# A two-layer hybrid backbone: convolution groups by seven products, norm squares added by GpSimd, modulation columns by transposes

**Profile.** One profiled execution on the slowest core, in us unless ns is written; L12 is line 12 of the kernel. 1 busy time (PEld: TensorE's weight loads), 2 busy tenths in 40 slices (PEclk: granted clock), 3 DMA queues, 4 the chain that ended last, 5 costly groups with the idle time before them and its releaser, 6 DMA issues.

```text
span 1955.7 us, 32367 instructions
## 1 busy us (share of the span) xinstructions
PE 1888.6 (97%) x13388; PEld 1344.3 (69%) x13388; DVE 984.7 (50%) x2002; ACT 580.8 (30%) x1340; POOL 102.8 (5%) x102
## 2 busy tenths in 40 slices
PE   6999999999999999999999999999989998999997
PEld 2444677776664448888888874445666666889997
DVE  2551576202782043445532365556857777056764
ACT  4121223522551021111100041224355777022210
POOL 0000231000000000000000000001211111000000
PEclk9999999999999999999999999999989999999999
DMA  7433101133301212222222231212224201344442
GB/s 293 172 123 135 73 22 44 65 151 124 137 3 43 97 63 76 92 90 90 86 76 81 70 124 65 79 65 73 87 88 174 88 2 66 115 144 165 159 163 97
DMA packets 28016, 193.71 MB, mean 99 GB/s; under 512 B 3004, under 2 KB 4285, under 8 KB 5854
## 3 DMA queue, kind: packets, MB, share of 16 engines
q1 hardware_dynamic: 27826, 191.51, 27.0%
q10 hardware_dynamic: 44, 0.14, 0.0%
HBM read 190.59 MB, written 1.05 MB: 98 GB/s over the span
## 4 chain that ended last, share of the span: by engine, by line
PE 89%; DVE 5%; ACT 3%; issue 1%; DMA 1%; POOL 0%; SPq 0%; ACTq 0%; DVEq 0%; POOLq 0%
PE psum L815 88%; DVE ws_sb L2320 2%; DVE gl_tmp_sb L2320 1%; ACT ws_sb L1777 1%; ACT arena_sb L1777 1%; DMA arena_sb<-w 1%; DVE ws_sb L2323 1%; ACT wide_sb L1777 0%; PE psum L1074 0%; DVE xT_sb L2323 0%; PE psum L1223 0%; ACT const_sb L1777 0%; PE psum L1234 0%; DVE ws_sb L2800 0%; DVE ws_sb L2801 0%
## 5 line engine op out<-in xcount | busy, mean ns | idle before, releaser
L815 PE MATMUL psum<-hT_sb,ring_sb 128*128 128x512 f32 (+3 forms) x1600 | 487.6, 456 | 1.1 <-ACT hT_sb L1777 1.1
L815 PEld LDWEIGHTS psum<-hT_sb,ring_sb 128*128 128x128 f32 (+1 forms) x1600 | 277.3, 189 | 194.3 <-issue 178.4
L1777 ACT ACTIVATE ws_sb<-psum 128x256 f32<-128x256 f32 (+5 forms) x373 | 164.6, 443 | 786.8 <-PE psum L815 775.5
L815 PE MATMUL psum<-arena_sb,ws_sb 128*128 128x256 f32 (+3 forms) x2064 | 345.1, 319 | 1.7 <-DVE hT_sb L2320 0.9
L815 PEld LDWEIGHTS psum<-arena_sb,ws_sb 128*128 128x128 f32 (+1 forms) x2064 | 289.7, 182 | 37.2 <-issue 12.7
L815 PE MATMUL psum<-arena_sb,ring_sb 128*128 128x256 f32 (+2 forms) x1200 | 293.9, 397 | 3.1 <-ACT arena_sb L1777 1.7
L815 PEld LDWEIGHTS psum<-arena_sb,ring_sb 128*128 128x128 f32 x1200 | 205.0, 192 | 83.5 <-issue 61.7
L815 PE MATMUL psum<-ring_sb,hT_sb 128*128 128x256 f32 (+3 forms) x1248 | 240.6, 372 | 0.1
L815 PEld LDWEIGHTS psum<-ring_sb,hT_sb 128*128 128x128 f32 (+1 forms) x1248 | 194.1, 176 | 52.9 <-issue 21.2
L2320 DVE TENSOR_TENSOR ws_sb<-ws_sb,psum 128x256 f32<-128x256 f32 (+2 forms) x218 | 87.6, 408 | 131.4 <-ACT ws_sb L1777 71.4
L2320 DVE TENSOR_TENSOR ws_sb<-ring_sb 128x512 f32<-128x512 f32 x132 | 89.2, 676 | 84.0 <-PE psum L815 80.0
(11 more groups left out here) (191 smaller groups left out, 1869.7 us busy)
## 6 DMA issues: line engine op xcount, KB each, us to landing
ring_sb<-w SPq DMA_DIRECT2D x146, 1024.0 KB, 4.8
hT_sb<-w SPq DMA_DIRECT2D x16, 1024.0 KB, 4.8
arena_sb<-w SPq DMA_DIRECT2D x8, 1024.0 KB, 19.0
ring_sb<-w SPq DMA_DIRECT2D x8, 768.0 KB, 4.0
xT_sb<-x SPq DMA_DIRECT2D x1, 2048.0 KB, 9.8
const_sb<-consts SPq DMA_DIRECT2D x1, 2048.0 KB, 10.5
y<-xT_sb SPq DMA_DIRECT2D x1, 1024.0 KB, 4.8
ring_sb<-w SPq DMA_DIRECT2D x2, 256.0 KB, 4.0
```

The source lines that it names most:

```text
L815: return nc.tensor.matmul(o, l, r, start=start, stop=stop, **kw)
L1777: return nc.scalar.activation(o, i, func, **kw)
```

**Timings so far.**

| what | value |
|---|---|
| time, median of 3 runs | 1953.9 us (1952.24 to 1958.18) |
| profiled execution, its own time | 1957.48 us |
| profiled execution, span | 1955.7 us |
| TensorE busy | 1888.6 us, 97% |
| VectorE busy | 984.7 us, 50% |
| ScalarE busy | 580.8 us, 30% |
| GpSimd busy | 102.8 us, 5% |
| TensorE's share of the chain that ended last | 89% |
| granted clock | 0.99 |

**Computes.**

```python
def odd_mixer(hc, hl, w_in, conv_w, ...):        # second layer
    def project(h):
        qkv, z, a_f, a_b, b_f, b_b = split_cols(h @ w_in, OD_SPLITS)
        qkv = jax.nn.silu(centred_conv(qkv, conv_w)).astype(f32)   # 5 taps
        q, k, v = split_cols(qkv, (GDN_KEY, GDN_KEY, GDN_VAL))     # 1024, 1024, 2048
        q = l2_normalize(q ...); k = l2_normalize(k ...)
...
def rms_norm(x, w):
    y = xf * lax.rsqrt(jnp.mean(xf * xf, axis=-1, keepdims=True) + EPS)
...
for i in range(DEPTH):                            # 2 layers
    sh1, sc1, g1, sh2, sc2, g2 = split(silu(c) @ mod_w[i] + mod_b[i], 6)
    hl = rms_norm(x, norm_mix[i]) * (1.0 + sc1) + sh1
    # mixer, then the same with norm_ffn and SwiGLU; context tokens alike with c_ctx
return rms_norm(x, final_norm)
```

**Change tried.** Three parts. The groups 4 to 15 of `qkv` (keys and values) are computed with the seven-product scheme; GpSimd makes their token sums and weight sums, ScalarE makes copies of half the width, VectorE adds two products into `raw`. For the four norms after the first one, GpSimd adds the squares of chunks 0 to 5, and TensorE sums three tiles in place of eight. Modulation rows become columns by transposes and a small reduction in place of matmuls with a picking matrix. Names were generalised from the up projections to all three stages.

```diff
+SEVENS = {"up0": (PLAIN[0], FC), "qkv": (4, 16), "up1": (PLAIN[1], FC)}
...
-    p.stage("qkv", [([(CB, KC)], 2)] * 16)
+    p.stage("qkv", [([(CB, KC)], 2)] * SEVENS["qkv"][0])
+    sevens("qkv")
...
+        SEVEN_BANKS = {"up0": ((4, 6), 5, 7), "qkv": ((0, 2), 1, 3), "up1": ((4, 6), 5, 7)}
...
# TensorE
-                    last = mm(psum[:, 5, 2 * t:2 * t + 2], late_row[:, t * P:(t + 1) * P], cm("pick")[:, 0:2])
+                    last = nc.tensor.transpose(psum[:, 5, t * P:(t + 1) * P], late_row[:, t * P:(t + 1) * P], ident)
...
+            def norm_total(tag):
+                lo = NORMS[tag][2] * CTX
+                pe.wait_ge(S["square_used"], NORM_AT[tag][0] * KC + KC - 3)
+                mm(psum[:, 5, lo:T], ones, wide[:, 2, lo:T], start=True, stop=False).then_inc(S["square_used"], 1)
+                for c in (KC - 2, KC - 1):
+                    pe.wait_ge(S["square"], NORM_AT[tag][0] * KC + c + 1)
+                    mm(psum[:, 5, lo:T], ones, wide[:, c % 2, lo:T], start=False, stop=(c == KC - 1)).then_inc(S["square_used"], 1)
...
-                    for c in (2 * g - 2, 2 * g - 1):
-                        if c >= 0:
-                            norm_sum(tag, c)
-                norm_sum(tag, KC - 2)
-                norm_sum(tag, KC - 1)
+                norm_total(tag)
...
+                if first < end:
+                    for g in range(max(first - 2, 0), first):
+                        for f in range(2):
+                            drained(pe, out_of(stage, g, f))
+                    sevens(stage, turned)
+                    pe.wait_ge(U["copies"], COPY["far", stage, end - 1])
+                    pe.wait_ge(U["adds"], ADD["up_near", stage, end - 1])
...
                 def p7(j):
+                    if j > first:
+                        pe.wait_ge(U["adds"], ADD["up_near", stage, j - 1])
+                    product(far_bank, summed(j, 3), side(2)).then_inc(U["products"], 1)
...
+                p1(first)
+                p2(first)
+                for j in range(first, end):
                     p6(j)
                     p7(j)
+                    if j > first:
                         p2(j)
                     p5(j)
+                    if j + 1 < end:
                         p1(j + 1)
                     p3(j)
                     p4(j)
+                    if after:
+                        after(j)          # turned(j): transposes of tiles 2j-2, 2j-1, key norms' sums
...
# ScalarE
+                for g in range(first, end):
+                    second_copied(stage, g)
+                    if g > first:
+                        activate(2 * g - 2)
+                    fourth_copied(stage, g)
+                    activate(2 * g - 1)
+                    besides(2 * g)
+                    if g + 1 < end:
+                        first_copied(stage, g + 1)
+                    act.wait_ge(U["products"], PRODUCT["p3", stage, g])
+                    act.wait_ge(C["conv"], 2 * g - 1)
+                    own(f(raw_halves(0)[1], half_width(psum[:, unit_bank(stage, g), :], 0), ACT.Copy).then_inc(U["copies"], 1), U["copies"])
+                    besides(2 * g + 1)
...
# VectorE
+                m = mod[:, 0, at:at + 4]
+                link(V.tensor_reduce(m, four_rows(5), AX_X, ALU.add))
+                own(tt(m, m, bc(cl("mod_b", at, 4), 2, 2), ALU.add).then_inc(S["late_taken"], 1), S["late_taken"])
...
+                for g in range(first, end):
+                    near_bank, far_bank = SEVEN_BANKS[stage][2], SEVEN_BANKS[stage][1]
+                    one, two, four = (half_width(a, 0) for a in SEVEN_HOMES[stage][2])
+                    dve.wait_ge(U["products"], PRODUCT["p2", stage, g])
+                    dve.wait_ge(U["copies"], COPY["p1", stage, g])
+                    own(tt(raw_halves(0)[0], one, half_width(psum[:, near_bank, :], 0), ALU.add).then_inc(U["adds"], 1), U["adds"])
+                    dve.wait_ge(U["products"], PRODUCT["p7", stage, g])
+                    dve.wait_ge(U["copies"], COPY["u4", stage, g])
+                    own(tt(raw_halves(1)[1], four, half_width(psum[:, far_bank, :], 0), ALU.add).then_inc(U["adds"], 1), U["adds"])
+                    if stage == "qkv" and g >= 10:
+                        l2_taken(g - 10)
+                    dve.wait_ge(U["copies"], COPY["far", stage, g])
+                    taps(2 * g)
+                    besides(2 * g)
+                    dve.wait_ge(U["products"], PRODUCT["p4", stage, g])
+                    own(tt(raw_halves(1)[0], two, half_width(psum[:, far_bank, :], 0), ALU.add).then_inc(U["adds"], 1), U["adds"])
+                    taps(2 * g + 1)
+                    besides(2 * g + 1)
...
# GpSimd
+            def norm_squares(tag):
+                n, lo = NORM_AT[tag][0], NORMS[tag][2] * CTX
+                for c in range(1, KC - 2):
+                    pool.wait_ge(S["square"], n * KC + c + 1)
+                    G_.tensor_tensor(wide[:, 2, lo:T], wide[:, 2, lo:T], wide[:, c % 2, lo:T], ALU.add).then_inc(S["square_used"], 1)
+                    pool.wait_ge(S["square_used"], n * KC + c)
...
+            def added_weights(stage):
+                first, end = SEVENS[stage]
+                for j in range(first, end):
...
+                    link(G_.tensor_tensor(s1, a[:, 0, :, 1, :], a[:, 1, :, 1, :], ALU.add))
+                    link(G_.tensor_tensor(s2, s1, a[:, 0, :, 0, :], ALU.subtract))
+                    G_.tensor_tensor(s3, a[:, 0, :, 0, :], a[:, 0, :, 1, :], ALU.subtract)
+                    G_.tensor_tensor(s4, a[:, 1, :, 0, :], s2, ALU.subtract).then_inc(U["sums"], 1)
...
+            norm_squares("ffn0")
+            norm_squares("mix1")
+            token_sums("qkv", "mix1")
+            added_weights("qkv")
...
             gdn()
+            norm_squares("ffn1")
+            norm_squares("fin")
```

More of the change, by code:

```diff
@@ L203, in make_plan, with sevens @@
     p = Plan()
+    def sevens(name):
+        for j in range(*SEVENS[name]):
+            p.seven[name, j] = p.block(name, CB, KC, "up", (name, j))
     def layer_tail(i):
@@ L207, in layer_tail @@
         p.stage(f"ff{i}", [([(CB, KC)], 2)] * PLAIN[i])
-        p.up[i] = [p.block("up", CB, KC, "up", (i, j)) for j in range(PLAIN[i], FC)]
+        sevens(f"up{i}")
         p.down[i] = [p.block("down", CB, 2 * n, "down", (i, g, k)) for g in range(D // CB) for k, n in enumerate(DOWN_PAIRS)]
@@ L412, in backbone @@
         hidden_sums = [area(where, at, HALF_FC, CTX) for where, at in ((extra, 0), (arena, FC * T + 4 * KC // 2 * CTX), (ws, 6400))]
+        UP_COPIES = (first_copy, second_copy, fourth_copy)
+        UP_SUMS = [weight_sums[:, n] for n in range(2)]
         p1_copy, u2_sum, u3_sum, u4_sum = (ws[:, 512 + CTX * n:512 + CTX * (n + 1)] for n in range(4))
@@ L597, in batch, with unit_no, unit_weights, unit_sums @@
             return s, ty, ty * 4 + 2 * s
[L599 to L605, removed]
-            return n, ring[:, (n - FIRST) % RING, :].rearrange("p (k c m n) -> p k c m n", k=2, c=4, m=2)
+        QKV_SIDES = area(arena, 4096, 4, 4, CTX)
+        QKV_SUMS = [area(where, at, 4, 4 * P) for where, at in ((ws, 6144), (extra, 0))]
+        QKV_COPIES = [ws[:, 8192 + CTX * n:8192 + CTX * (n + 1)] for n in range(3)]
+        SEVEN_HOMES = {"up0": (sides, UP_SUMS, UP_COPIES), "qkv": (QKV_SIDES, QKV_SUMS, QKV_COPIES), "up1": (sides, UP_SUMS, UP_COPIES)}
+        SEVEN_BANKS = {"up0": ((4, 6), 5, 7), "qkv": ((0, 2), 1, 3), "up1": ((4, 6), 5, 7)}
+        LATENTS_ONLY = {"up0": 0, "qkv": 0, "up1": 1}
+        UNITS = [(stage, j) for stage in SEVENS for j in range(*SEVENS[stage])]
+        def unit_no(stage, j):
+            return UNITS.index((stage, j))
+        def unit_weights(stage, j):
+            n = plan.seven[stage, j]
+            return n, ring[:, (n - FIRST) % RING, :].rearrange("p (k c m n) -> p k c m n", k=2, c=4, m=2)
+        def unit_sums(stage, j):
+            return SEVEN_HOMES[stage][1][unit_no(stage, j) % 2]
+        def unit_bank(stage, j):
+            return SEVEN_BANKS[stage][0][unit_no(stage, j) % 2]
+        def raw_halves(tile):
+            return [raw[:, tile, :, PAD + P * u:PAD + P * (u + 1)] for u in range(2)]
         def down_block(i, k):
@@ L695, in up_counts @@
             made, copied, added = [], [], []
[L696 to L710, removed]
+            for stage, (first, end) in SEVENS.items():
+                gated = stage.startswith("up")
+                made += [("p1", stage, first), ("p2", stage, first)]
+                copied.append(("p1", stage, first))
+                for j in range(first, end):
+                    made += [("p6", stage, j), ("p7", stage, j)]
+                    made += [("p2", stage, j)] if j > first else []
+                    made.append(("p5", stage, j))
+                    made += [("p1", stage, j + 1)] if j + 1 < end else []
+                    made += [("p3", stage, j), ("p4", stage, j)]
+                    copied += [("u2", stage, j), ("u4", stage, j)]
```

(148 more changed lines are left out.)

82 lines of the change are left out of this document (38 added, 44 removed).

**Effect.** The edit cost 1.3% of the run time.

The changed kernel takes 1981.31 us (median of 4, 1977.91 to 1982.78) beside 1954.8 before (median of 4): ratio 1.0132, 95% interval 1.0111 to 1.0153. It is 1.3% slower, outside the predicted range. The first fence is from the page of the changed kernel: engines (busy, share, instructions), then three rows of the 40 slices (a slice is 49.5 us).

The account below looks back on a forecast made before the run. TensorE, busy 97% of the span, was taken to bound the kernel. Convolution 21, norms 13 and modulation columns 10 us made 44 saved; about 11 back left 33 net: 1921 us, range 1908 to 1938.

Parts of the forecast that it names:

- another us or two: Whole kernel: GpSimd and VectorE disturbing each other was expected to give back another us or two.
- hidden: Convolution: GpSimd's four sums of a group, 4.3 us at 1.08 us per operation, fit unseen in a 14 us group.
- The other gives-back: Losses set against the 44 us saved: late add, stage entry and exit, key scales, reductions, disturbance; about 11 us in all.
- the key groups' late add: Convolution: VectorE's add for the next seventh product lands at 4.5 us, TensorE arrives at 3.5; 1 us lost in each of four groups.
- entering and leaving the stage: Convolution stage: its start and end were expected to cost some 3 us.
- the key scales: Convolution: long key scales on ScalarE and their multiplications on VectorE were expected to cost 3 us.
- small reductions: The small reductions were expected to give back 1 to 2 us.
- seven products should save 21: Convolution: twelve groups of two tiles, each saving 1.8 us of TensorE's matmul work, 21 us.
- the forecast 12.09 us: Convolution: time in which a group's seven products repeat, read off the first feed-forward, instead of 13.9 us.
- the norms: Column sums of four norms: eight chunks become three, saving 4.3 us for each of two and 2.1 for two others, 13 us.
- the columns: Modulation columns: 80 transposes needing 9 to 10 us replace 160 matmuls holding TensorE 19.9 us; about 10 us less.
- The rival for slower: Convolution: GpSimd's sums double VectorE's work, groups take 21 us instead of 14.6; 2000 us; slower by over 0.3% had 0.04.

**Why the prediction was wrong.**

The prediction was 1921 us (1908 to 1938), 33 us faster; the time was 1981.3 beside 1954.8, 26.5 slower, and 60 from the forecast.

**The main cause.** GpSimd's weight sums for the convolution groups run at the same moment as VectorE's taps (the convolution's multiply-adds) of a group's first tile and stretch them, and the add that frees TensorE's next bank is queued behind these taps. With the sums cut to 8 of 512 columns and nothing else changed, the kernel took 1936.7 us, 45 less. In the profiles the convolution stage lasts 283.4 us with the sums and 239.3 with cut ones: 44 us, of two sorts. About 12 are lost at the entry, where the sums for the first two groups fall on the queries' taps and TensorE waits 6.7 us for a copy instead of 0.8. The other 32 are lost in the next eight groups (145.6 against 113.4 us).

**The step that failed.** The prediction allowed "another us or two" for GpSimd and VectorE disturbing each other, and called the sums hidden because their 4.3 us fit in a 14 us group. The sums did fit, at 6.2 us: TensorE never waited for them. But four taps went from 3.1 to 6.0 us in each group, on the one stretch of VectorE's queue that the path passes through. A busy time that fits in a group says nothing about what the engine beside it is doing meanwhile. Starting the same sums after the add, over the second tile's taps, made the kernel 34 us faster (1947.1), though the four taps, now the second tile's, took 6.7 us. The place was the cost.

**The clock, left out.** The prediction priced waits as waits. In the key groups TensorE waited 4.1 us a group, its granted clock was 0.87 on the mean, and the first eight matmuls after a wait took up to 3.78 us instead of 1.89, so they ran at the lower of the two levels, 1.2 GHz instead of 2.4. Filling the waits of four groups with matmuls of no use took the kernel to 1969.4 us, with the taps as slow as before, and the convolution stage from 283.4 to 273.5. These 10 are part of the 44.

**The other gives-back, too small.** The prediction took off about 11 us in all, though its terms add up to 12 to 14: 4 for the key groups' late add, 3 for entering and leaving the stage, 3 for the key scales, 1 to 2 each for small reductions and for the disturbance. The first three, 10 us, are waits that have nothing to do with GpSimd. With the sums cut, the convolution stage was still 4.2 us longer than the plain one (239.3 against 235.1), where seven products should save 21: 25 us were lost to waits and to what follows them. The 1 us for each of four key groups was right in kind; it came five times and measured 1.3 us, or 1.54 with the gap around it. Making the add first as well took the key groups to the forecast 12.09 us and the kernel from 1936.7 to 1927.2. The miss was ScalarE's key scales: 5.2 us of waiting and 1.7 us of low clock after it in one group, against 3 us allowed for them and VectorE's multiplications together, and another 3 us in the last group and 3.5 at the end of the stage. So even undisturbed the convolution part as built was no gain: the kernel took 1936.7 us with cut sums, and 1933.1 with the convolution's seven products taken out and the other two parts kept.

**What was right.** In the profiles the norms gained about 14 us (4.1, 5.2, 2.1 and 2.8; forecast 13) and the columns about 11 (forecast 10, less 1 to 2 for the reductions). With the convolution plain and both of them kept the kernel took 1933.1 us, 21 less than before by the medians of timed runs, which is the firmer number and what these two terms forecast; it leaves some 7 us for the columns, so that their share lies between 7 and 11. TensorE's own work in a seven-product group is 12.09 us as read off the feed-forward.

**The rival for slower.** The prediction's strongest way to slower was that GpSimd's sums stretch all of VectorE's work in a group to twice its time, until VectorE bounds the kernel: groups of 21 us, 2000 us in all. The stretching was right, the path to the time was not. Only three of a group's eight long taps were stretched, value groups took 17.2 us, and VectorE was busy for 13.9 of them. The stretch worked through an order of queueing that the prediction had itself described, with the undisturbed taps in it. That the rival's 2000 us lies within 1% of the time is luck. All ways to slower together had been given a chance of 0.04.

**What to carry to other kernels.**

Before moving work to GpSimd, list what VectorE does at the moment when that work becomes ready, and whether anything of another engine stands behind it. If neighbouring events release both, as here, they meet in every group; waiting for a later semaphore with the one that has slack gave 34 us back here. The add that another engine waits for belongs ahead of long work in the queue, as far as the add after it allows: here moving it up made the next add late. Both moves in one kernel were not tried. A recurring wait of some 4 us on TensorE cost more than itself here; count the slower matmuls after it. And price the plain form against the best case with all its waits: with the sums cut and the add moved the stage took 231.5 us, only 3.6 less than the plain one, of the 21 saved in work.

**What the runs showed of the hardware.**

- GpSimd's `tensor_tensor` of 128x512 float32 and VectorE's `scalar_tensor_tensor`, both reading two tiles of SBUF, slow each other: VectorE's 0.75 us went to between 1.63 and 1.85 (and the 0.48 us of a 128x256 tap to 1.37), GpSimd's instructions from about 1.3 to 1.6 or 1.7. In the long overlaps they keep step: the taps repeat every 1.67 us, GpSimd's sums every 1.55 to 1.67. GpSimd's undisturbed time is that of its adds of squares of the same shape, with VectorE idle, in the changed kernel:

```profile
638.54 1.27 POOL L3080 TENSOR_TENSOR wide_sb<-wide_sb 128x512 f32<-128x512 f32 x1 [19.33 <-ACT wide_sb L1825]
```

- VectorE's add of an SBUF and a PSUM operand, amid a GpSimd sum in the key groups of the changed kernel, kept its 0.42 us. The first tap, a `tensor_scalar` with one SBUF tile, went there from 0.49 to 0.92 us, and the 128x256 one of the queries from 0.35 to 1.25.
- The Trainium skill, "SBUF — State Buffer", section "Who interferes with whom", states that a VectorE instruction with two SBUF inputs contends with a GpSimd instruction that reads SBUF, that one with a single SBUF input does not unless it is in a two-port mode, and that the one that issues second blocks until the first is done. The trace agrees on the first for the taps and on the second for the add; whether the slower `tensor_scalar` was in a two-port mode no run shows. Of the third it shows the alternation only: one tap and one sum in about 1.67 us, where 0.75 alone and 1.27 alone would be 2.02 one after the other. By these numbers the two overlap in part.
- Which of GpSimd's four sums costs VectorE most was not tried.
